# An encoder layer with product-key retrieval: 14 of 128 chunks' U products computed in an earlier stage, and the order of the rounds rearranged

### Which function is being tuned?

```python
def peer(x, wq, subkeys, u, v):              # per block of 128 tokens; 8 heads, 128 keys, top 16
    q = (xc @ wq).reshape(TOKEN_BLOCK, PEER_HEADS, 2, PEER_HALF)
    sc = jnp.einsum('thcd,hcnd->thcn', q, subkeys)
    s_top, i_top = lax.top_k(sc, PEER_TOPK)
    ...
    best, pos = lax.top_k(cand, PEER_TOPK)
    eidx = jnp.take_along_axis(cidx, pos, axis=-1)      # 128 of 16384 experts for each token
    g = jax.nn.softmax(best, axis=-1)
    act = jax.nn.gelu(jnp.einsum('td,thkd->thk', xc, u[eidx]))
    return jnp.einsum('thk,thkd->td', g * act, v[eidx])

def encoder_layer(x, ...):                   # two batches: 256 and 1024 tokens, D_MODEL 1024
    ...                                      # differential attention beside Fourier mixing
    x = layer_norm(DEEPNORM_ALPHA * x + mix, ln1_g, ln1_b)
    return layer_norm(DEEPNORM_ALPHA * x + peer(x, ...), ln2_g, ln2_b)
```

### Which lines change?

The last chunk of 14 odd rounds (5, 7, ... 31) has its U product computed ahead, in one F32 product from the unsplit U and x, during the fill; its Gelu output goes to a new DRAM buffer `hidden` and is loaded again in its round, where only the gates and V are applied. U slots are counted over the other 114 chunks. In a round ScalarE and VectorE take V's splits before most of U's, with one order for rounds with a chunk ahead and one for the others; odd rounds get six parts of VectorE's gathered rows to seven of even ones. In `sums` the fifth tile comes before the whole tiles' last chunk, and each V buffer is given back on its own (`v_free`). In the fill's end the next tile's retrieval comes before the prompt's layer norm. Buffers are moved to make room.

```diff
+AHEAD = [ROUND * q + ROUND - 1 for q in range(1, NR, 2)][-14:]
+COMPUTED = [c for c in range(NK) if c not in AHEAD]
+AHEAD_SLOTS, GAINS_AHEAD = 3, len(AHEAD) - 3
...
-LAST = [*range(NT_P, NG), *(NG + t for t in (2, 3, 0, 1, 4))]
-LAST_PARTS = [(0, 2), (2, 3), (3, 4), (4, 5), (5, 7), (7, 8)]
+LAST = [*range(NT_P, NG), *(NG + t for t in (2, 3, 4, 0, 1))]
+LAST_PARTS = [(0, 2), (2, 3), (3, 4), (4, 5), (5, 6), (6, 8)]
...
-DVE_ORDER = ("p 1 1 1 1 1 1 g0 1 l0 1 1 1 u3 g1 v0 l1 1 1 v1 g2 v2 l2 v3 u4 1 1 g3 1 l3 1 u5 1 1 u6 1 1 "
+DVE_ORDER = ("p 1 1 1 1 1 g0 1 l0 v0 1 v1 1 1 g1 v2 l1 u3 v3 1 1 g2 1 u4 l2 1 1 1 g3 1 l3 1 u5 1 1 u6 1 1 1 "
              "n 1 1 m a0 1 1 1 a1 *")
+DVE_AHEAD = ("p 1 1 1 1 1 g0 1 l0 v0 1 v1 1 g1 v2 l1 v3 1 g2 1 l2 g3 u3 l3 u4 1 1 1 u5 1 1 1 "
+             "n 1 1 m a0 1 1 1 a1 *")
...
-            share = [2 if r < NR - 1 else 1 for r in mine]
+            share = [(7, 6)[r % 2] if r < NR - 1 else 3 for r in mine]
...
+            def load_ahead(k):
+                if k >= AHEAD_SLOTS:
+                    sp.wait_ge(ahead_mm, k - AHEAD_SLOTS + 1)
+                sp.dma_start(u_ahead[k % AHEAD_SLOTS].rearrange("p c i -> p (c i)"), ut[AHEAD[k]])\
+                    .then_inc(ua_in[k % AHEAD_SLOTS], 16)
...
+                sp.wait_ge(ahead_ev, k + 1)
+                sp.dma_start(hidden[k], hid_ahead[k % 2]).then_inc(ahead_out[k % 2], 16)
...
+            def load_hidden(c):
+                sp.wait_ge(al_done, c - 1)
+                sp.dma_start(hid[c % 2], hidden[AHEAD.index(c)]).then_inc(ahead_in, 16)
...
             def load_v(q, e):
                 if q:
-                    sp.wait_ge(y_mm, q * NA)
+                    sp.wait_ge(v_free, (q - 1) * ROUND + e + 1)
...
+            for k in range(len(AHEAD)):
+                act_e.wait_ge(ahead_mm, k + 1)
+                if k >= 2:
+                    act_e.wait_ge(ahead_out[k % 2], 16 * (k // 2))
+                evac(hid_ahead[k % 2].rearrange("p (h t) -> p h t", h=2), act_psum[k % 2][:, :, 0:HN],
+                     ACT.Gelu_apprx_tanh).then_inc(ahead_ev, 1)
...
-            for t in (*HELD, *LOOKED[:2]):
+            for t in (*HELD, LOOKED[0]):
                 scores_of(t)
+            for k in range(len(AHEAD)):
+                pe.wait_ge(ua_in[k % AHEAD_SLOTS], 16 * (k // AHEAD_SLOTS + 1))
+                if k >= 2:
+                    pe.wait_ge(ahead_ev, k - 1)
+                for c in range(DC):
+                    for h in range(2):
+                        last = nc.tensor.matmul(act_psum[k % 2][:, h, 0:HN], u_ahead[k % AHEAD_SLOTS][:, c, :],
+                                                x_ahead[:, c, h * HN:(h + 1) * HN], start=(c == 0), stop=(c == DC - 1))
+                last.then_inc(ahead_mm, 1)
+            scores_of(LOOKED[1])
...
+                pe.wait_ge(y_add, q * NA + (ND + 1))
+                for e in range(ROUND):
+                    last = part(ND - 1, e)
+                    if e < ROUND - 1 and not final:
+                        last.then_inc(v_free, 1)
+                last.then_inc(y_mm, 1)
                 for t in range(WHOLE):
                     last = part(t, ROUND - 1)
                     if final:
                         last.then_inc(y_mm, 1)
-                pe.wait_ge(y_add, q * NA + (ND + 1))
+                if not final:
+                    last.then_inc(v_free, 1)
...
                 for e in range(ROUND):
-                    activations(q, slot, e)
+                    if q * ROUND + e in COMPUTED:
+                        activations(q, e)
                 sums(q, first, final)
...
+            for piece in retrieval(NT_P, pre, None, 5):
+                piece()
+            restart()
             for t in range(NT_P):
                 ln_stats(t)
             ln_apply(4, 0, NT_P, y_done, 2, 32, gains_p)
-            for piece in retrieval(NT_P, pre, None, 5):
-                piece()
-            restart()
```

More of the change, by code:

```diff
@@ L117, in build @@
 def build(nc, x, ln_g, ln_b, w_in, lq1, lk1, lq2, lk2, subln_g, w_f, b_f, w_out, ln1_g, ln1_b,
-          wq, skt, pu, ut, pv, ln2_g, ln2_b, dft_sample, dft_prompt, dft_chan, gates, kept, held, out):
+          wq, skt, pu, ut, pv, ln2_g, ln2_b, dft_sample, dft_prompt, dft_chan, gates, kept, held, hidden, out):
     ctx = ExitStack()
@@ L278, in build @@
         ident_h = wk(P // 2).bitcast(BF16)
-        tab = big[:, 8 * D:10 * D].bitcast(BF16).rearrange("p (g k n) -> p g k n", g=8, k=4)
+        tab = qk[:, 0:2 * D].bitcast(BF16).rearrange("p (g k n) -> p g k n", g=8, k=4)
         hot_flat = hot.rearrange("p w b n -> p (w b n)")
@@ L315, in build @@
         gates_g = gb[:, 2 * D - NG_S * NSLOT:2 * D].rearrange("p (t s) -> p t s", t=NG_S)
-        staged = [big[:, a * D:(a + 2) * D] for a in (2, 4)]
-        gains_p = (big[:, 8 * D:9 * D], big[:, 9 * D:10 * D])
-        gains_s = (big[:, 18 * D:19 * D], big[:, 19 * D:20 * D])
+        staged = [wbuf[:, a * D:(a + 2) * D] for a in (0, 2)]
+        u_ahead = [wbuf[:, (4 + k) * D:(5 + k) * D].rearrange("p (c i) -> p c i", c=DC) for k in range(AHEAD_SLOTS)]
+        x_ahead = xtb[1][:, :, (NG - NT_P) * P:]
+        hid_ahead = [gb[:, D:D + TD], wbuf[:, 7 * D:7 * D + TD]]
+        assert D + TD <= 2 * D - NG_S * NSLOT
+        gains_p = (big[:, 0:D], big[:, D:2 * D])
+        gains_s = (wbuf[:, 0:D], wbuf[:, D:2 * D])
+        assert (len(COMPUTED) - 3) % U_SLOTS == 0
         twin = [ctx.enter_context(nc.psum_tensor(f"twin{b}", [P, 1024], F32)) for b in range(4)]
@@ L382, in build @@
         v_in = [sem(f"v_in{e}") for e in range(ROUND)]
+        ua_in = [sem(f"ua_in{k}") for k in range(AHEAD_SLOTS)]
+        ahead_mm, ahead_ev, ahead_in = sem("ahead_mm"), sem("ahead_ev"), sem("ahead_in")
+        ahead_out = [sem(f"ahead_out{k}") for k in range(2)]
         held_out, held_in = sem("held_out"), sem("held_in")
@@ L393, in build @@
         wholes = sem("wholes")
+        v_free = sem("v_free")
         row_in_p = [sem(f"row_in_p{k}") for k in range(RING_P)]
@@ L412, in build, with nth @@
         NA = ND - WHOLE
+        def nth(c):
+            return sum(1 for k in COMPUTED if k < c)
         def place_of(t):
@@ L517, in _ @@
             sp.wait_ge(wq_mm, 8 * len(QUERY_BLOCKS))
-            for rows, v in zip(gains_p, (ln2_g, ln2_b)):
-                sp.dma_start(rows, v.partition_broadcast(P)).then_inc(gain_in[2], 16)
+            def load_ahead(k):
[3 more added lines that the diff above has]
+                    .then_inc(ua_in[k % AHEAD_SLOTS], 16)
+            for k in range(AHEAD_SLOTS):
+                load_ahead(k)
             for k, t in enumerate(HELD):
@@ L522, in _ @@
                 sp.dma_start(held[k], staged[k]).then_inc(held_out, 16)
+            for k in range(len(AHEAD)):
+                if k == GAINS_AHEAD:
+                    sp.wait_ge(merged_p, NG_P)
+                    for rows, v in zip(gains_p, (ln2_g, ln2_b)):
+                        sp.dma_start(rows, v.partition_broadcast(P)).then_inc(gain_in[2], 16)
+                if k + AHEAD_SLOTS < len(AHEAD):
+                    load_ahead(k + AHEAD_SLOTS)
+                sp.wait_ge(ahead_ev, k + 1)
+                sp.dma_start(hidden[k], hid_ahead[k % 2]).then_inc(ahead_out[k % 2], 16)
             for t in range(NT_P):
@@ L540, in _, with load_u @@
             v_by_j = pv.rearrange("(i j) d -> j i d", j=NK)
[L542 to L545, removed]
+            def load_u(n):
+                if n >= U_SLOTS:
+                    sp.wait_ge(h_mm, n - U_SLOTS + 1)
+                sp.dma_start(u_raw[n % U_SLOTS][:, :], ut[COMPUTED[n]]).then_inc(u_in[n % U_SLOTS], 16)
+            def load_hidden(c):
+                sp.wait_ge(al_done, c - 1)
+                sp.dma_start(hid[c % 2], hidden[AHEAD.index(c)]).then_inc(ahead_in, 16)
             def load_gates(c):
@@ L562, in _ @@
             sp.wait_ge(g_out[0], 16 * (ND + 1))
+            for k in range(2):
+                sp.wait_ge(ahead_out[k], 8 * len(AHEAD))
             load_u(0)
@@ L566, in _ @@
             store_gates(ND - 1, 1)
+            sp.wait_ge(started, 1)
+            load_u(2)
             sp.wait_ge(held_out, 16 * NH)
             load_held(0)
-            for e in range(ROUND):
+            for e in range(2):
                 load_v(0, e)
-            sp.wait_ge(started, 1)
-            load_u(2)
             sp.wait_ge(g_out[1], 16 * (ND + 1))
@@ L575, in _ @@
                 load_gates(c)
+            for e in range(2, ROUND):
+                load_v(0, e)
             for q in range(NR):
@@ L580, in _ @@
                 for k in range(ROUND):
[L581 to L584, removed]
+                    c = q * ROUND + k
+                    if c in COMPUTED and nth(c) + U_SLOTS < len(COMPUTED):
+                        load_u(nth(c) + U_SLOTS)
+                    if c + 2 < NK:
+                        load_gates(c + 2)
+                    if c + 2 in AHEAD:
+                        load_hidden(c + 2)
                 for n in range(1, NH):
```

(84 more changed lines are left out.)

### Where does the old version spend its time?

The page is one execution under the profiler, slowest core; times in us unless marked ns, Lnnn a source line. Parts: engine busy times, 40 slices in busy tenths (PEclk is TensorE's granted clock), DMA queues, the critical chain, the costliest instruction groups (busy, mean ns, idle before and its releaser), DMA issues.

```text
span 3446.3 us, 44354 instructions
## 1 busy us (share of the span) xinstructions
PE 3022.8 (88%) x15308; PEld 2427.8 (70%) x15342; DVE 2937.1 (85%) x5509; ACT 967.9 (28%) x1641; POOL 1961.0 (57%) x1660
## 2 busy tenths in 40 slices
PE   8899997777987047786999999999999999999996
PEld 5464443554476036665899989888989999998985
DVE  5359879997998987785989899988888898979898
ACT  1310012553011037784222222222213122222221
POOL 0005777433656668885454554556566666767671
PEclk9799999998998569998999999999999999999998
DMA  8108999655999806467888988788989999999994
GB/s 269 38 26 287 394 401 361 207 169 216 327 332 395 353 13 145 107 140 203 287 301 281 343 286 320 274 333 318 356 316 364 337 347 345 340 347 337 368 341 176
DMA packets 449477, 956.48 MB, mean 278 GB/s; under 512 B 193649, under 2 KB 220401, under 8 KB 448753
## 3 DMA queue, kind: packets, MB, share of 16 engines
q0 software_dynamic: 184320, 671.17, 53.5%
q1 hardware_dynamic: 264944, 282.56, 24.6%
HBM read 902.24 MB, written 51.38 MB: 277 GB/s over the span
## 4 chain that ended last, share of the span: by engine, by line
PE 47%; DVE 3%; issue 2%; DMA 1%; POOL 1%; SPq 1%; ACT 0%; DVEq 0%; POOLq 0%; ACTq 0%
PE twin L1341 24%; PE twin L1354 23%; POOL big L693 1%; SPq L560 1%; DMA u_raw<-in_ut 0%; DMA late_sb<-in_pv,idx_sb 0%; DVE xln L1803 0%; DVE peer_sb L1803 0%; DMA peer_sb<-in_pv,idx_sb 0%; DMA xln<-in_pu,idx_sb 0%; DVE ul_sb L1586 0%; DVE small L1914 0%; PE twin L1310 0%; DVE xln L1927 0%; DVE xln L1929 0%
## 5 line engine op out<-in xcount | busy, mean ns | idle before, releaser
L1341 PE MATMUL twin<-xh_sb,uh_sb 128*128 128x320 f32 x2048 | 471.0, 311 | 39.4 <-issue 16.1
L1341 PE MATMUL twin<-xl_sb,uh_sb 128*128 128x320 f32 x2048 | 469.6, 311 | 0.0
L1341 PE MATMUL twin<-xh_sb,ul_sb 128*128 128x320 f32 x2048 | 469.4, 311 | 0.0
L719 POOL DMA_INDIRECT late_sb<-in_pu,idx_sb x210 | 303.1, 1443 | 166.4 <-DVE big L1792 108.1
L1354 PE MATMUL twin<-vh_sb,ah_sb 128*128 128x512 f32 x1280 | 394.4, 389 | 0.0
L1354 PE MATMUL twin<-vl_sb,ah_sb 128*128 128x512 f32 x1280 | 394.2, 389 | 0.0
L1354 PE MATMUL twin<-vh_sb,al_sb 128*128 128x512 f32 x1280 | 394.2, 389 | 0.0
L719 POOL DMA_INDIRECT late_sb<-in_pv,idx_sb x212 | 295.3, 1393 | 164.8 <-issue 59.1
L1341 PEld LDWEIGHTS twin<-xh_sb,uh_sb 128*128 128x128 f32 x2048 | 346.4, 189 | 44.6 <-issue 42.1
L1341 PEld LDWEIGHTS twin<-xl_sb,uh_sb 128*128 128x128 f32 x2048 | 345.5, 189 | 0.0
L1341 PEld LDWEIGHTS twin<-xh_sb,ul_sb 128*128 128x128 f32 x2048 | 345.1, 189 | 0.0
(11 more groups left out here) (269 smaller groups left out, 6257.6 us busy)
## 6 DMA issues: line engine op xcount, KB each, us to landing
u_raw<-in_ut SPq DMA_DIRECT2D x128, 512.0 KB, 7.1
v_raw<-in_pv SPq DMA_DIRECT2D x128, 512.0 KB, 7.6
spread_gates<-wbuf SPq DMA_DIRECT2D x5, 4096.0 KB, 20.7
spread_gates<-big SPq DMA_DIRECT2D x5, 4096.0 KB, 20.9
gate_sb<-spread_gates SPq DMA_DIRECT2D x64, 320.0 KB, 6.3
big<-spread_gates SPq DMA_DIRECT2D x64, 320.0 KB, 5.5
wbuf<-in_dft_sample SPq DMA_DIRECT2D x4, 2048.0 KB, 20.2
xln<-in_x SPq DMA_DIRECT2D x10, 512.0 KB, 8.0
```

Source lines behind the costliest of these rows:

```text
L719: pool.indirect_dma_start(ring[k], None, (pu, pv)[v], bass.IndirectOffsetOnAxis(ap=idx[:, NG_P + g, c:c + 1], axis=0))\
L1341: last = nc.tensor.matmul(act_psum[e % 2][:, h, 0:HN], lhs[k_u][:, k, :], rhs[:, k, h * HN:(h + 1) * HN], start=(k == 0 and rhs is xh and ...
```

### How long did it take before?

| | before |
|---|---|
| time, median of 3 runs | 3461.61 us (3456.54 to 3471.16) |
| profiled execution | 3448.15 us, span 3446.3 us |
| busy, share of the span | TensorE 88%, VectorE 85%, GpSimd 57%, ScalarE 28% |
| DMA | 956.48 MB, mean 278 GB/s |
| chain that ended last | `activations` 23.5%, `sums` 23.5% |

### What was predicted before the run?

The prediction took TensorE to set the time in the steady rounds, U products and sums alternating without a gap. It summed -98.6 + 29 - 3 + 28 + 12 = -32.6 us, so about 3429 us, range 3390 to 3468 us.

### Faster or slower?

Run time went up by 0.59%.

The changed kernel takes 3482.21 us (median of 13 runs, 3471.75 to 3497.23) against 3464.73 us for the kernel before (3453.09 to 3471.16): ratio 1.0059, 95% interval 1.0045 to 1.0073. It is slower, by 17.5 us between the medians and about 20 us by the ratio, where 3429 us were forecast. The profiled execution after, 3497.23 us with a span of 3495.4 us, is the longest of its 13, and the one before, 3448.15 us, lies under its 13, so that the traces show more loss than the medians do.

A forecast was written before the change was run, and what follows sets the result against it.

The forecast's parts named there:

- 14 products leave TensorE's path: Rounds: each chunk's U product is worth 7.04 us on TensorE's path; taking 14 out of odd rounds removes 98.6 us.
- 28 us of split waits in the short rounds: 14 short rounds: sums right after the third chunk's product wait for its split, about 2 us each, 28 us.
- 12 us of late gathers: Rounds some 6% denser at DMA share 0.93 to 0.94 leave nearly no room; late gathers add 12 us.
- grows by 29 us: Fill: 11.9 MB of added loads and stores at 410 GB/s, on DMA engines already full, lengthen it by about 29 us.
- less 3 us: Fill's end: the layer norm overlapping the turn takes some 3 us off the added time.
- 122 was set: Fill: the 14 chunks' F32 products take 8.7 us a chunk, 122 us in all, while TensorE stands idle.
- gathers at a full DMA would hold VectorE back: Rounds: delayed splits and sums lose the 98.6 us again, the fill's 26 stay: about 3488 us; slower by over 0.5%: 0.14.

### Why was the prediction wrong?

The measured outcome, 0.59% slower (1.0045 to 1.0073), has one main cause: in the new order of the splits VectorE stands idle for 1.75 us ahead of V's third split in each of the 32 rounds, 56 us in all, and TensorE meets that lateness in its own waits. With nothing altered but two gathered rows of each round, moved into that gap from ahead of the second gated multiply (in rounds with three chunks computed, one of them from ahead of the third), the kernel went from 1.0059 to 0.9966 of the time before, about 32 us, and the rounds from 1830.3 to 1783.0 us. The old order of the splits, put back in the rounds with four chunks computed, gave 0.9957. The forecast was 33 us faster and the outcome 20 us slower; the gap accounts for 32 of these 53 us, and what else the rounds lost is told at the end of this section.

- **That 14 products leave TensorE's path and are worth 98.6 us there: the size was right, the path was not.** A full round (four chunks computed) without a wait is 55.4 us, and each product 7.04. But this is what TensorE would gain if it set the pace. Before, VectorE waited 79.1 us for TensorE's sums in the rounds, which is slack; after, 16.4 us. VectorE's work hardly changed (1602.6 to 1589.9 us), so shorter rounds can only come out of its idle time, and the new order added to that instead.
- **That the rounds give back no more than 28 us of split waits in the short rounds (three chunks computed) and 12 us of late gathers: this is the step that failed.** By it the rounds would take 1815.2 - 98.6 = 1716.6 us and 40 more; they took 1830.3, which is 114 more. The sum had no term for V's splits ahead of U's: it put the new order's waits at nothing outside the 14 short rounds. The full rounds, which it left alone, lost 70 us more than before in the profiled runs (87.4 against 17.2). With no chunk ahead at all, the same order, with tile five's sum moved as well, made the kernel 1.31% slower. The term for the short rounds was well sized by itself: the waits for the third chunk's split, the ones it meant, came to 27.2 us in the 14 of them. The least in a round was 0.9 us and the rest varies from round to round, so that part of the agreement is chance. In all, the 13 short rounds among rounds 1 to 30 lost 41.9 us.
- **That the fill (the stretch with the gathers of the prompt) grows by 29 us because its DMA engines are full, less 3 us: right in kind, a little high.** From query projections to the rounds' first product it grew by 21.6 us (513.3 to 534.9). With no chunk ahead it took 510.2 us, so that the chunks ahead cost 24.7 us there, and the rest of the change gained about 3 us. Leaving out 5.8 MB of loads brought the fill's end 14.3 us sooner, at 398 GB/s; the kernel's time (1.0047) did not separate from 1.0059. The Trainium skill, "Trainium Kernel Development and Optimization", Key Constraints, says that DMAs issued from SP and from GpSimd run on the same 16 engines and interleave; the trace agrees, with 414 GB/s in that stretch after the change and 410 before, while VectorE, which works on the gathered rows, fell from 39.99 to 26.27 busy us in 40. The products themselves took 120.86 us where 122 was set.
- **That, if it ended slower, gathers at a full DMA would hold VectorE back and the short rounds would stay as long as before (3488 us): the engine was right, the main reason wrong.** DMA share in the rounds was 0.88, against 0.89 before. VectorE did wait longer for gathered rows, 106 us against 79, but its largest new wait was in its own order, and it showed first in the full rounds, before any chunk was left out: rounds 1 to 4 took 57.4 to 59.5 us instead of 55.4. The short rounds became shorter, and the full ones lost the time. That 3488 us is near the measured 3482 is chance.

Why the 1.75 us come back in every round: ScalarE makes V's third high split only after it has rounded the second chunk's gated result, and that needs VectorE's multiply first. So the multiply, ScalarE's two operations and V's low split follow each other, and gathered rows that are ready stand behind the split. The Trainium skill, "PSUM — Partial Sum Buffer", Engine vs sequencer instructions, calls the queues of VectorE and ScalarE strict FIFO; the trace agrees, since two rows put ahead of that split ran back to back in the gap.

The largest wait on TensorE was not the cause. It waited about 51 us ahead of fourth chunks for their U split; with that split moved forward the wait fell to 7.5 us, and the time was 3485 us, since 37 us appeared ahead of tile five's sum. With that sum also put back in its old place these went too, but the short rounds lost 89.1 us instead of 41.9; the time was 3484 us. Each time TensorE only met VectorE's lateness elsewhere, and each time V's splits were held up for 56.1 us.

Not settled: with either of the two repairs (rows moved into the gap, old order in full rounds) the rounds take about 1783 us, 66 us over 1815.2 - 98.6, where 40 had been set. With the rows moved, 20 of the 66 us are TensorE's own work taking longer (1705.0 us busy against 1783.3 - 98.6), and the others are its waits. VectorE's waits for gathered rows were 95 us with the rows moved and 118 us with the old order back, against 79 before, so late gathers are a candidate for part of these. No run tried that. It is also not shown how much of the repair is the filled gap and how much the second multiply, which the same edit moves ahead of two rows; and since the kernel with no chunk ahead lost 45 us while VectorE still waited 57.7 us for TensorE's sums, the order costs time even where VectorE has slack.

### What carries over to other kernels?

Taking work off the engine that never waits is worth its size only as far as the other engines keep up. Before counting the gain, set beside the shorter time what the next engine needs: here 1716.6 us would have left VectorE 127 us beside its work, and before the change it already stood idle for 134 us on other things than TensorE's sums. On an in-order engine, look in a new order for a producer on another engine that itself waits for this engine's last operation; put independent work of that length between the two. A wait on the busiest engine names where it met the late one; if removing it moves it, look for the standing wait upstream.

### What did the runs show of the hardware?

After some waits TensorE came back slowly. Behind a wait of 10.1 us in the changed kernel the granted clock was 0.55 in the first 3.4 us, mostly the lower of its two levels (1.2 of 2.4 GHz), and 1.00 in the sums after it; that chunk took 8.66 us, where one behind a wait of 1.49 us, at 1.00, took 7.29. A wait of 2.44 us ended in a chunk at 0.81 and one of 2.47 us in a chunk at 1.00, so the length of the wait alone doesn't tell which it will be. Over all rounds the granted clock was 0.97 after the change and 0.99 before, beside 31 us more of TensorE's own work than 1783.3 - 98.6; no run separates what of these 31 us the clock makes. The view of busy times, first behind the wait of 10.1 us and in the sums after it, then the chunks behind the waits of 2.44 and 2.47 us:

```profile
2376.10:2379.50 3.40, 3.38 (x14) 3.40 (x15) 3.40 (x6) 0.00 (x0) 0.39 (x1) 0.55 0.98 392
2384.80:2412.00 27.20, 27.20 (x122) 22.50 (x122) 25.04 (x40) 3.35 (x4) 21.88 (x15) 1.00 0.90 306
```

```profile
1850.30:1859.00 8.70, 8.70 (x49) 8.70 (x50) 8.09 (x17) 1.69 (x2) 4.24 (x3) 0.81 0.49 167
2592.54:2599.80 7.26, 7.26 (x49) 7.26 (x50) 6.65 (x10) 1.69 (x2) 3.67 (x3) 1.00 0.87 316
```
